# Norm weight moved from the rows into the input weights, early tiles and sine table in another order, last normed rows weighted on GpSimd

### Which function is being tuned?

```python
def _rmsnorm(x, g):
    y = xf * lax.rsqrt(jnp.mean(xf * xf, axis=-1, keepdims=True) + EPS)
    return (y * g)

h = _rmsnorm(x, norm1_g[l])               # x (1024, 1024)
z = h @ w_in[l]                           # combined input projection
a_x, a_g, b_q, b_k, b_v, b_g, b_a, c_q, c_k, c_v = jnp.split(z, splits, axis=-1)
y_a = _rglru_group(a_x, a_g, ...)         # convolution, gates, linear recurrence
y_b = _gla_group(b_q, b_k, b_v, b_g, b_a, ...)
y_c = _swa_group(c_q, c_k, c_v, cos, sin, ...)   # windowed attention, rotary
x = x + jnp.concatenate([y_a, y_b, y_c], axis=-1) @ w_out[l]
x = x + _hier_moe(_rmsnorm(x, norm2_g[l]), ...)  # 32 experts, 2 of them per token
```

### What was edited?

The first norm's weight is no longer multiplied into the rows. It is loaded as a column `g1` (4 KB, in place of a broadcast to 128 partitions) and multiplied into each input weight matrix: for the split ones in the pass that makes the high part and the pass that makes the low part, for `wQ` and `wVG` in an extra pass of ScalarE. `wA` is loaded in two halves, `wQK` ahead of the small constants. The transposes of tiles 4 to 7 come after units 1 and 2, two tiles each; the sine table's arguments are computed ahead of `QK_lo`, and the sines after two of the four evacuations of the second half. For the last row tile, GpSimd multiplies the second norm's weight into the raw rows, half by half, and ScalarE applies the row scale afterwards. The store of that tile is issued by SyncE after two halves of expert 0's weights (before: by ScalarE, while SyncE had issued four, and the two of `w_down`); the fourth half waits until expert 0's rows are gathered. The routing weights and the overflow count are computed before `lo(0, 3)`. Left out of the diff are renamed semaphores and their counts.

```diff
...
         kg = sb("kg", [P, HD])
+        g1 = sb("g1", [P, KD])
         cw = sb("cw", [P, CONV_W, 2])
...
                 if t == 3:
-                    sp_.dma_start(wA, rows(w_in, C_A, 512)).then_inc(w_in_full[0], 16)
+                    for h, full in ((0, w_in_full[0]), (4, w_in_full[5])):
+                        sp_.dma_start(wA[:, h:h + 4, :], rows(w_in, C_A, 512)[:, h:h + 4, :]).then_inc(full, 16)
+            sp_.dma_start(wQK, rows(w_in, C_BQ, 256)).then_inc(w_in_full[1], 16)
             sp_.dma_start(posi[:, :], a["positions"][0].rearrange("(k p) -> p k", p=P),
...
                 sp_.dma_start(wibd[r:r + 64, j, r:r + 64], a["lru_wi"][0, blk]).then_inc(c_late, 16)
-            sp_.dma_start(wQK, rows(w_in, C_BQ, 256)).then_inc(w_in_full[1], 16)
             sp_.dma_start(wKVA[:, :, 0:256], rows(w_in, C_CK, 256)).then_inc(w_in_full[2], 16)
...
                     sp_.wait_ge(wo_ps, 6 * NT)
-                    for j in range(4):
+                    for j in range(2):
                         expert_half(0, j)
-                else:
-                    sp_.wait_ge(xn_ready, t + 1)
-                    sp_.dma_start(xn_d[t * P:(t + 1) * P, :], xn[t % 2]).then_inc(xn_stored[t % 2], 16)
+                sp_.wait_ge(xn_ready, t + 1)
+                sp_.dma_start(xn_d[t * P:(t + 1) * P, :], xn[t % 2]).then_inc(xn_stored[t % 2], 16)
+            expert_half(0, 2)
+            sp_.wait_ge(e_x[0], 16)
+            expert_half(0, 3)
             for j in range(4, 6):
...
             for t in range(NT):
+                if t == NT - 1:
+                    pool.wait_ge(xn_stored[t % 2], 16 * (t // 2))
+                    for h in range(2):
+                        c = slice(h * P // 2, (h + 1) * P // 2)
+                        pool.wait_ge(x2_ready, 2 * t + h + 1)
+                        nc.gpsimd.tensor_tensor(by_run(xn[t % 2], KD)[:, c], natural(x2[:, t, :], KD)[:, c],
+                                                by_run(g2p, KD)[:, c], ALU.mult).then_inc(xn_gained, 1)
                 pool.wait_ge(x2_ss, t + 1)
                 link(nc.gpsimd.tensor_scalar(rs[:, t:t + 1], ss[:, t:t + 1], 1.0 / D, EPS, ALU.mult, ALU.add))
                 nc.gpsimd.tensor_tensor(rs[:, t:t + 1], rs[:, t:t + 1], half_neg[:, 0:1],
                                         ALU.pow).then_inc(x2_rs, 1)
-
                 pool.wait_ge(x2_rs, t + 1)
-                pool.wait_ge(xn_scaled, t + 1)
-                if t == 0:
-                    pool.wait_ge(g2_ready, 1)
-                nc.gpsimd.tensor_tensor(xn[t % 2], xn[t % 2], g2p, ALU.mult).then_inc(xn_ready, 1)
-                pool.wait_ge(xn_ready, t + 1)
+                if t < NT - 1:
+                    pool.wait_ge(xn_scaled, t + 1)
+                    if t == 0:
+                        pool.wait_ge(const_ready, 3)
+                    nc.gpsimd.tensor_tensor(xn[t % 2], xn[t % 2], g2p, ALU.mult).then_inc(xn_ready, 1)
+                    pool.wait_ge(xn_ready, t + 1)
 
...
 
+            act.dma_start(g1[:, :], a["norm1_g"][0].rearrange("(k p) -> p k", p=P),
+                          allow_slow_non_contiguous=True).then_inc(c_in, 16)
             act.wait_ge(const_ready, 1)
-            act.dma_start(g1b, bc(a["norm1_g"][:, :], [P, D])).then_inc(c_in, 16)
 
...
                 hT_round(u)
-            act.wait_ge(w_in_full[0], 16)
-            for q in range(4):
-                c = slice(q * 2 * BANK, (q + 1) * 2 * BANK)
-                nc.scalar.copy(A_hi[:, c], ring[:, 0, c]).then_inc(w_hi_ready, 1)
+
+            def gained(dst, src, n):
+                for k in range(KD):
+                    c = slice(k * n, (k + 1) * n)
+                    last = nc.scalar.mul(dst[:, c], src[:, c], g1[:, k:k + 1])
+                last.then_inc(w_by_act, 1)
+
+            act.wait_ge(c_in, 16)
+            for k in range(KD):
+                if k % 4 == 0:
+                    act.wait_ge((w_in_full[0], w_in_full[5])[k // 4], 16)
+                c = slice(k * BANK, (k + 1) * BANK)
+                nc.scalar.mul(A_hi[:, c], ring[:, 0, c], g1[:, k:k + 1]).then_inc(w_by_act, 1)
             for t in range(4, NT):
...
                 evac(m, zA[:, m, 0:BANK])
-                for h in range(2):
-                    hT_round(8 + 2 * m + h)
-            act.wait_ge(w_in_full[1], 16)
-            nc.scalar.copy(QK_hi[:, :], ring[:, 1, 0:KD * 256]).then_inc(w_hi_ready, 1)
+                if m == 0:
+                    act.wait_ge(w_in_full[1], 16)
+                    gained(QK_hi, ring[:, 1, 0:KD * 256], 256)
+                if m in (1, 2):
+                    for u in range(4):
+                        hT_round(4 * m + 4 + u)
+            for m in range(2):
+                evac(4 + m, zA[:, m, BANK:T])
             act.wait_ge(c_late, C_LATE)
-            act.wait_ge(c_in, 16)
-
             act.wait_ge(rope_arg, 1)
...
             nc.scalar.activation(sp[:, 1, :], sp[:, 0, :], ACT.Exp).then_inc(lam_e, 1)
-            for m in range(4):
+            for m in range(2, 4):
                 evac(4 + m, zA[:, m, BANK:T])
             act.wait_ge(w_in_full[2], 16)
             act.wait_ge(w_in_full[3], 16)
-            nc.scalar.copy(KVA_hi[:, :], ring[:, 2, 0:KD * (256 + GLA_R)]).then_inc(w_hi_ready, 1)
+            gained(KVA_hi, ring[:, 2, 0:KD * (256 + GLA_R)], 256 + GLA_R)
             for hf in range(2):
                 for m in range(2):
                     evac(PROJ_G + 2 * hf + m, zG[:, m, hf * BANK:(hf + 1) * BANK])
+                if hf == 0:
+                    act.wait_ge(w_in_full[4], 16)
+                    gained(ring[:, 3, :], ring[:, 3, :], 512)
 
...
             qk_square(1)
+            act.wait_ge(w_in_full[5], 32)
+            gained(ring[:, 4, :], ring[:, 4, :], 512)
             act.wait_ge(gla_b, 1)
...
                     act.wait_ge(c_in, 32)
-                    nc.scalar.copy(by_run(g2p, KD), natural(g2b, KD)).then_inc(g2_ready, 1)
+                    nc.scalar.copy(by_run(g2p, KD), natural(g2b, KD)).then_inc(const_ready, 1)
                 h2T_evac(t, 0)
                 act.wait_ge(x2_ready, 2 * t + 2)
                 if t:
                     act.wait_ge(x2_ss, t)
                 nc.scalar.activation(uc[:, 0, :], x2[:, t, :], ACT.Square,
                                      accum_out=ss[:, t:t + 1]).then_inc(x2_ss, 1)
+                if t == NT - 1:
+                    act.wait_ge(xn_gained, 2)
+                    act.wait_ge(x2_rs, t + 1)
+                    nc.scalar.mul(xn[t % 2], xn[t % 2], rs[:, t:t + 1]).then_inc(xn_ready, 1)
+                    continue
                 act.wait_ge(x2_rs, t + 1)
...
             act.wait_ge(wo_ps, 6 * NT)
-            hi(0, 0)
-            act.wait_ge(xn_ready, NT)
-            act.dma_start(xn_d[(NT - 1) * P:, :], xn[(NT - 1) % 2]).then_inc(xn_stored[(NT - 1) % 2], 16)
-            for j in range(1, 4):
+            for j in range(3):
                 hi(0, j)
             act.wait_ge(rt_arg, 1)
             nc.scalar.activation(kT[:, 328:368], kT[:, 288:328], ACT.Exp).then_inc(rt_exp, 1)
             x_hi_evac(0, 0)
+            hi(0, 3)
             silu(0)
...
                 dve.wait_ge(x_rs, t + 1)
-                if t == 0:
-                    dve.wait_ge(c_in, 16)
-                V.scalar_tensor_tensor(xs[:, t, :], xs[:, t, :], rs[:, t:t + 1], g1b, ALU.mult,
-                                       ALU.mult).then_inc(x_scaled, 1)
+                V.tensor_scalar(xs[:, t, :], xs[:, t, :], rs[:, t:t + 1], None, ALU.mult).then_inc(x_scaled, 1)
 
...
                 hT_rest(u)
-            for q in range(4):
-                c = slice(q * 2 * BANK, (q + 1) * 2 * BANK)
-                dve.wait_ge(w_hi_ready, q + 1)
-                V.tensor_tensor(A_lo[:, c], ring[:, 0, c], A_hi[:, c].bitcast(F32), ALU.subtract).then_inc(w_lo_ready, 1)
+
+            def gained_rest(lo_, src, hi_, n):
+                for k in range(KD):
+                    c = slice(k * n, (k + 1) * n)
+                    last = V.scalar_tensor_tensor(lo_[:, c], src[:, c], g1[:, k:k + 1], hi_[:, c].bitcast(F32),
+                                                  ALU.mult, ALU.subtract)
+                last.then_inc(w_by_dve, 1)
+
+            for k in range(KD):
+                c = slice(k * BANK, (k + 1) * BANK)
+                dve.wait_ge(w_by_act, k + 1)
+                V.scalar_tensor_tensor(A_lo[:, c], ring[:, 0, c], g1[:, k:k + 1], A_hi[:, c].bitcast(F32), ALU.mult,
+                                       ALU.subtract).then_inc(w_by_dve, 1)
             for t in range(4, NT):
                 x_scale(t)
             for u in range(8, 2 * NT):
                 hT_rest(u)
-            dve.wait_ge(w_hi_ready, W_QK)
-            V.tensor_tensor(QK_lo[:, :], ring[:, 1, 0:KD * 256], QK_hi[:, :].bitcast(F32),
-                            ALU.subtract).then_inc(w_lo_ready, 1)
-
             inv = 1.0 / (10000.0 ** (np.arange(0, HD, 2, dtype=np.float32) / np.float32(HD)))
...
```

(54 more changed lines are left out.)

### What did one profiled run look like?

How to read it: one execution, slowest core, us unless ns; L and a number is a source line. 1 busy time by engine, 2 the same in 40 slices (tenths; PEclk the granted TensorE clock), 3 DMA queues, 4 the chain that set the end, 5 groups by cost and what they waited for, 6 DMA issues and landing times.

```text
span 1097.5 us, 14075 instructions
## 1 busy us (share of the span) xinstructions
PE 995.3 (91%) x4840; PEld 775.4 (71%) x4840; DVE 843.7 (77%) x997; ACT 646.7 (59%) x791; POOL 318.4 (29%) x257
## 2 busy tenths in 40 slices
PE   4989999999997999859999999999999999999940
PEld 3767845555555788747888888888888888888830
DVE  5454986568777566559989898998999898989936
ACT  6323544333443433437787878787878788787810
POOL 4100013233320222212435344343534343442100
PEclk9999998999998999869999999999999999999985
DMA  7600150000004000358999999999999999999939
GB/s 249 169 1 1 32 199 1 1 1 1 1 1 173 39 39 39 145 214 318 372 389 374 390 379 397 389 383 391 387 388 376 388 369 394 390 388 380 380 118 359
DMA packets 61796, 258.10 MB, mean 235 GB/s; under 512 B 19448, under 2 KB 21512, under 8 KB 37184
## 3 DMA queue, kind: packets, MB, share of 16 engines
q1 hardware_dynamic: 50960, 235.36, 56.4%
q0 software_dynamic: 9360, 17.03, 4.1%
q10 hardware_dynamic: 1440, 5.24, 1.2%
HBM read 249.50 MB, written 25.17 MB: 250 GB/s over the span
## 4 chain that ended last, share of the span: by engine, by line
PE 60%; DMA 4%; DVE 1%; ACT 1%; issue 1%; POOL 0%; SPq 0%; POOLq 0%; ACTq 0%
PE bank L1971 32%; PE bank L1981 16%; PE bank L1934 7%; PE bank L1961 3%; DMA ring<-assignment_rows 3%; PE bank L1993 1%; PE bank L1883 1%; DMA xn_scratch<-zG 1%; PE bank L1872 1%; DMA hT<-xn_scratch,idx 0%; DMA assignment_rows<-zA,asg 0%; DVE late L1637 0%; POOL zG L655 0%; DVE w_lo L1444 0%; SPq L550 0%
## 5 line engine op out<-in xcount | busy, mean ns | idle before, releaser
L1444 DVE TENSOR_TENSOR w_lo<-ring,w_hi 128x2048 fp32r<-128x2048 f32 x192 | 435.8, 2286 | 46.5 <-ACT w_hi L966 46.1
L966 ACT CAST w_hi<-ring 128x2048 fp32r<-128x2048 f32 x192 | 368.0, 1918 | 108.5 <-DMA ring<-in_moe_w_up_dram 56.1
L1971 PE MATMUL bank<-w_hi,x_hi 128*128 128x512 f32 x512 | 203.9, 398 | 3.6 <-DVE w_lo L1444 2.2
L1971 PE MATMUL bank<-w_hi,x_lo 128*128 128x512 f32 x512 | 200.7, 392 | 0.0
L1971 PE MATMUL bank<-w_lo,x_hi 128*128 128x512 f32 x512 | 200.0, 391 | 0.0
L1698 PE MATMUL bank<-ring,hT 128*128 128x512 f32 x256 | 115.9, 608 | 0.0
L1971 PEld LDWEIGHTS bank<-w_hi,x_hi 128*128 128x128 f32 x512 | 96.7, 189 | 23.7 <-issue 2.6
L1971 PEld LDWEIGHTS bank<-w_hi,x_lo 128*128 128x128 f32 x512 | 96.6, 189 | 21.0
L1971 PEld LDWEIGHTS bank<-w_lo,x_hi 128*128 128x128 f32 x512 | 96.8, 189 | 19.3
L683 POOL COPY asgc<-asg 128x1 int32 x28 | 33.6, 1202 | 240.4 <-ACT zA L991 240.4
L1698 PEld LDWEIGHTS bank<-ring,hT 128*128 128x128 f32 x256 | 48.6, 194 | 57.9 <-issue 57.0
(11 more groups left out here) (321 smaller groups left out, 1634.7 us busy)
## 6 DMA issues: line engine op xcount, KB each, us to landing
ring<-in_moe_w_gate_dram SPq DMA_DIRECT2D x64, 1024.0 KB, 7.9
ring<-in_moe_w_up_dram SPq DMA_DIRECT2D x64, 1024.0 KB, 8.8
ring<-in_moe_w_down_dram SPq DMA_DIRECT2D x64, 1024.0 KB, 8.6
late<-in_x_dram SPq DMA_DIRECT2D x16, 512.0 KB, 8.3
ring<-assignment_rows SPq DMA_DIRECT2D x16, 512.0 KB, 6.0
ring<-in_w_in_dram SPq DMA_DIRECT2D x3, 2048.0 KB, 11.6
ring<-in_w_out_dram SPq DMA_DIRECT2D x2, 2048.0 KB, 10.9
out_dram<-late ACTq DMA_DIRECT2D x8, 512.0 KB, 5.4
```

The costliest lines, as they stand in the source:

```text
L966: nc.scalar.copy(w_hi[m][:, :], raw[m]).then_inc(e_hi, 1)
L1444: V.tensor_tensor(w_lo[m][:, :], raw[m], w_hi[m][:, :].bitcast(F32), ALU.subtract).then_inc(e_lo, 1)
L1971: last = M(bank[bk][:, :], l[b][:, xk], w[j][:, wk], start=(kk == 0 and n == 0), stop=(kk == KD - 1 and n == 2))
```

### How fast was the old version?

| | before |
|---|---|
| median of 3 runs | 1102.25 us (1097.27 to 1104.38) |
| the profiled execution's own time | 1099.24 us |
| span of the profiled execution | 1097.5 us |
| TensorE (PE) busy | 995.3 us, 91% |
| VectorE (DVE) busy | 843.7 us, 77% |
| ScalarE (ACT) busy | 646.7 us, 59% |
| GpSimd (POOL) busy | 318.4 us, 29% |
| mean granted TensorE clock | 0.961 |

### What happened to the run time?

New time over old: 0.9845, so faster.

The changed kernel took 1084.2 us (median of 4 runs, 1082.51 to 1087.44) against 1101.86 us (4 runs, one more than in the table of before, 1097.27 to 1104.38). The ratio is 0.9845 with a 95% interval of 0.982 to 0.9869, so it is 17.1 us faster (14.4 to 19.8). The profiled execution took 1082.93 us, with a span of 1081.2 us.

A forecast was written before the change was run, and what follows sets the result against it. The prediction took TensorE to bound the kernel nearly everywhere, so its idle time counts: 8.5 - 1 + 7.5 = 15 us off 1102.25 us, or 1087 us, with a range of 1078 to 1097 us.

The forecast's parts named there:

- the early term: Kernel start and first waits: about 8.5 us saved, less 1 us for extra passes over wQ and wVG.
- the late one: Change from output projection to experts: 7.5 us saved through an earlier gather and an earlier first low part of expert 1.
- Start: Beginning of the kernel: tiles 0 to 2 go as they arrive, so the first product comes some 3 us earlier.
- The waits of 1.6 and 4.2 us: TensorE's idle times for hT_lo (1.6 us) and for an evacuation held up by the sines (4.2 us) both go.
- Extra weight passes: Additional passes over wQ and wVG on ScalarE, which has room there, cost 1 us.
- Turn to the experts: After the output projection: gather starts near 469 instead of 474.64 us, 5.6 us; with earlier routing weights, 7.5 us.
- the gather's 4.48 us: Fetch of expert rows before the change: 4.48 us; the forecast counted only its earlier start, 5.6 us.
- 2 us more through the earlier routing weights: Expert 1's first low part moves about 2 us further, as the routing weights no longer stand ahead of it.
- The strongest way to the other side: Weight passes and the fourth half, started only behind the gather, hold TensorE up by 20 us, giving 1107 us.

### Why was the prediction right, and where its terms were not?

The forecast was 1087 us, 15 us less than before; 1084.2 us was measured, 17.1 us less. The direction and the places were right, and two of the terms were of the wrong size, in opposite directions. That the sum came so near is in part luck: the early term was too small by some 4 to 5 us, the late one too large by 3 us.

**Main cause.** TensorE stood idle at the start and twice in the first 70 us, and the early part of the change (norm weight in the matrices, new order of tiles, loads and sine table) took most of that idle time away. With this part alone the kernel took 1087.4 us against 1103.5 us, by the ratio of all runs 12.7 us less (7.4 to 18.1). With the late part alone (last tile weighted by GpSimd and stored behind two weight halves, fourth half behind the gather, routing weights sooner) it took 1097.2 us, 4.1 us less (1.0 to 7.2). The whole change brought 17.1 us. These intervals are too wide to show that the parts add up; the medians alone give 16.1 and 6.3 us, and 17.7 us for the whole. The traces show it better: with the early part alone the last product of the output projection started at 442.8 us, in the whole change at 442.5 us and before at 456.3 us, and with the late part alone the first down product came 50.8 us after it, in the whole change 50.6 us and before 55.1 us.

**Start, forecast 3 us.** The first product moved from 22.04 to 18.41 us in the two traces, 3.6 us. Over all traces it lay at 22.0 to 23.8 us with the weight in the rows (three) and at 18.4 to 19.7 us with the weight in the matrices (five): the medians are 5.0 us apart. The broadcast weight landed at 10.57 us; without it the first tile is scaled at 7.91 us, and a scaling takes 0.75 us, before 1.28 us. The forecast did not have one thing more: the third tile's load no longer shares the DMA engines with the 512 KB of the broadcast. ScalarE took up this tile at 8.17 us without waiting for it, before at 8.91 us after 2.12 us of waiting, and the fourth at 9.41 instead of 10.82 us. No run takes these causes apart.

**The waits of 1.6 and 4.2 us, forecast to go.** They went. With the order alone and the weight left in the rows, TensorE took 77.0 us from the first product to the first key and value product, before 85.1 us. The forecast left out what followed the 4.2 us of idle time: a mean granted clock of 0.66 over 68 to 72 us, part of it at the lower level of 1.2 GHz. In the reordered kernel the clock is 1.00 there, which makes up 1.7 of the other 2.3 us. The Trainium skill, TensorE: Matmul & The Clock Gate, "HAM oscillation — how this bites in real kernels", has TensorE throttled again after waits between bursts of products. The trace agrees at this place: the reduced clock comes right behind the gap and goes with it. But the kernel keeps little of it. All six kernels with the new order have a stretch of reduced clock later, between 154 and 165 us, at the end of 32 products of one column and with TensorE never idle, and with the old order and the same number of such stretches (two) the way from the first product to the attention loop took 159.4 us, with the new one 152.9 us. That is 6.5 us for 5.8 us of waits.

**Extra weight passes, forecast 1 us of cost.** They cost nothing that shows: 152.9 us from the first product to the attention loop with the passes (the whole change) and 152.9 us without them (order alone). ScalarE had the room.

So the early term, forecast as 7.5 us, was too small: it measured 12.7 us by times, with 7.5 us at the very end of the interval. By traces it is 5.0 us for the start and 6.5 us for the order, 11.5 us. (Its three parts, 3, 1.6 and 4.2 us, also add up to 8.8 us, where the forecast wrote 8.5.) The 13.8 us between the two traces hold about 3.3 us that are not the change: with the very same early instructions another kernel took 159.4 us where the profile before had 162.7 us, because the clock was not reduced at 164 to 176 us.

**Turn to the experts, forecast 7.5 us.** This step failed in size: it measured 4.5 us between the traces and 4.1 us by times when it stood alone. The forecast was right that `idx` would set the start of the gather and no longer the store, which had taken 8.97 us. Counted from the start of the last product of the output projection, the gather was issued at 11.1 us, before at 18.3 us: 7.2 us earlier, where 5.6 us were forecast, as `idx` itself came at 9.9 instead of 12.3 us (and the issue 1.2 us behind it, where the forecast had 0.4). Of these 2.4 us, 1.5 us are the clock: the router products took 3.46 us before, at a granted clock of 0.50, and 1.98 us after; with the old late part and the new early part they took 1.98 us too, so this is not the work of the late part. Another 0.8 us are GpSimd's weight pass beside VectorE's routing steps: before, a step on 128x4 elements took 1.02 us, until the pass ended. With the old late part and the new early part it was another step, 2.08 us instead of 0.23 us, and `idx` came at 11.8 us. This wait of VectorE went with the pass, and the forecast had not seen it. Two other things took more away from the forecast than this gave.

- The forecast kept the gather's 4.48 us. In the changed kernel it took 6.12 us, as GpSimd's issue ran beside VectorE's low parts (the step that subtracts the rounded weights) and lasted 2.88 us instead of 1.31 us. With VectorE held silent until the rows were there, the issue took 1.31 us and the rows landed after 4.38 us. That kernel won nothing, as the low parts then came later: first product 21.3 us after the output projection, 20.7 us in the changed kernel.
- It had expert 1 gain 2 us more through the earlier routing weights. In the changed kernel VectorE had these done by 469.1 us, and later sat 3.4 us idle for the rounding of expert 1's first half, whose weights landed 7.0 us after their issue. They were held up by the 3 MB put behind the gather: with 2 of those 3 MB moved behind this half, it landed after 5.1 us. With the fourth half and `w_down` issued at once, and not behind the gather, the gather took 9.6 us, the half 5.0 us, and the first down product came 51.5 us after the output projection, 50.6 us in the changed kernel. So whether the fourth half is put off decides 0.9 us; what makes up the 4.5 us is the gather issued 7.2 us earlier, less 1.6 us for its length and 1.0 us lost in expert 1, within a few tenths.

The Trainium skill, SBUF — State Buffer, "Who interferes with whom", states that a VectorE instruction with two SBUF inputs contends with a GpSimd instruction that reads SBUF. The low part has two (`ring` and `w_hi`), and the issue reads `idx` from SBUF; the two lengths of the issue, 2.88 and 1.31 us, agree with it. The same section infers that such a VectorE instruction does not stall a DMA that GpSimd issues; the indirect DMA here was held up, and the measurement decides. The section also states that whoever issues first gets the shared pair of ports for the whole instruction, said of VectorE in its two-port modes. The routing step of 2.08 us that ends with GpSimd's pass would fit that, but no run shows its mode. That it is these ports, and not something else that the two engines share, no run here separates. The Trainium skill, DMA: Bandwidth & Descriptors, "Issuing engines are not separate DMA queues", states that transfers of all issuing engines interleave on the same 16 DMA engines. The trace agrees: the store issued by ScalarE beside 6 MB issued by SyncE took 8.97 us, and 4.5 us when SyncE issued it with 2 MB ahead of it.

**The strongest way to the other side** was that the weight passes and the late fourth half hold TensorE up by 20 us. The passes didn't, and the fourth half was rounded from 466.50 us and its low part done at 471.3 us, before TensorE came to it at 475.5 us.

**The tail** was not in the forecast. It was 2.1 us longer in the profile after, but over eight traces it lay between 41.9 and 46.3 us without regard to the part changed (42.3, 42.7, 44.3, 44.4 and 44.8 us among them); no cause in the change is shown.

### What carries over to other kernels?

Where TensorE bounds a kernel, look for its idle time at the start and where one stage turns into the next. Look also at the granted clock behind each gap, but compare whole stages: here a 4.2 us wait was followed by 1.7 us lost to reduced clock, and when the wait was gone a like stretch of reduced clock came 90 us later. When a transfer is taken out of the critical chain, find what ends next at that place (here `idx`, 6 us before the old start), and don't carry over the length of the following step if it will then run beside other work. Putting transfers off to protect one of them moves the cost to whatever waits for the same bytes next.

### What did the runs show of the hardware?

- The issue of an indirect DMA by GpSimd took 2.9 us beside VectorE's subtractions of two SBUF tensors, in each of four kernels (2.87 and 2.88 us), and 1.31 us with VectorE silent, in each of the other four; the landing moved from 6.1 to 4.4 us when only VectorE was made to wait.
- A VectorE step on 128x4 elements took 2.08 us beside a GpSimd pass of 2.35 us and ended with it; without the pass beside it the step took 0.23 us. A reduction of 128x4 elements beside the same pass took 0.16 us, as it did without it.
- The gather took 9.6 us when 4 MB of weights had been issued 3 to 6 us before it, and 6.1 us when 3 of them were held back; the issue took 2.9 us in both.
- With identical instructions the stage from the first product to the attention loop took 162.7 and 159.4 us: the granted clock was reduced over 164 to 176 us in one and 1.00 in the other. A single pair of traces doesn't tell such 3 us from a gain.
- The granted clock fell to 0.50 with TensorE never idle in seven of eight traces, within 1.3 us of the end of 32 products of one column each (3.6 to 4.3 us in all); what lowered it there no run separates.
